# Dense gates by two fp32r passes over an unweighted one-hot, in steps spread beside the next tile's routing

## The edit

The gate of a token is split in two values, the high one rounded to fp32r (`ghi`) and the rest (`rT[:, 3]`). The one-hot of the second operand (`hotB`) stays unweighted and is compared only; that of the first (`hotA`) is weighted twice, with the high value into `hotHi` and with the low one in place. TensorE then takes two fp32r matmuls for each token in place of one f32 matmul. The steps of the first two dense tiles stand two blocks apart, beside the routing of the next tile, and those of the third at every block; for the third VectorE makes `hotHi`. The projected queries are laid out by tile. The split of the dots over the blocks changes, and so do the places of the first loads of the v table.

```diff
@@ -76,10 +76,13 @@
 UR = 8
 
 
-ROUTE_AT = [0, 0, 36, 72]
-ROUTE_U, ROUTE_DOTS = 18, 8
-HOT_AT = [20, 56, 92]
-REST_AT = 108
+ROUTE_AT = [0, 0, 20, 56]
+ROUTE_U, ROUTE_DOTS = [0, 18, 32, 32], [0, 2, 30, 30]
+TURN_AT = [18, 54, 90]
+HOT_AT, HOT_EVERY = [22, 58, 94], [2, 2, 1]
+STEP_AT = [HOT_AT[t] + HOT_EVERY[t] * n for t in range(DT) for n in range(16)]
+REST_AT = STEP_AT[-1] + 1
+COMPARE_AFTER = {STEP_AT[m] - (3 if HOT_EVERY[m // 16] == 2 else 2): m for m in range(16 * DT)}
 EARLY_DOTS = 8
 WQ_EARLY = 3
 WIDE, NARROW = [4, 5, 5, 4, 5], [3, 4, 4, 3, 4]
@@ -89,7 +92,7 @@
 PAIRS = PAIR_AT[-1] + 1
 SOFT_TICK = 33
 AHEAD = 2
-FIRST_DOWN = 113
+FIRST_DOWN, DOWN_EVERY = 115, 2
 CHUNK_T = 32
 CPT = P // CHUNK_T
 CHUNKS_G = TD // CHUNK_T
@@ -100,7 +103,7 @@
 
 
 def lowered_at(t, tick):
-    return ROUTE_AT[t] + share(ROUTE_U, tick)
+    return ROUTE_AT[t] + share(ROUTE_U[t], tick)
 
 
 SOFT_AT = [lowered_at(t, SOFT_TICK) + 1 for t in range(NT)]
@@ -232,13 +235,14 @@
 
         hhi, hlo = at(127, "hhi", [P, DC, TD], F32R), at(139, "hlo", [P, DC, TD], F32R)
         urow = [at(151 + 4 * k if k < 6 else 195 + 4 * (k - 6), f"urow{k}", [P, D])[:] for k in range(UR)]
-        pqT, act_s = at(45, "pqT", [P, PH, TD]), at(57, "act_s", [P, 4, TD])
+        pqT, act_s = at(45, "pqT", [P, DT, PH, P]), at(57, "act_s", [P, 4, TD])
         wqhi0, wqlo0 = at(151, "wqhi0", [P, WQ_EARLY, DC, P], F32R), at(163, "wqlo0", [P, WQ_EARLY, DC, P], F32R)
         wqhi, wqlo = at(29, "wqhi", [P, 2, DC, P], F32R), at(37, "wqlo", [P, 2, DC, P], F32R)
         uraw, uhi, ulo = at(63, "uraw", [P, 4, DC, P]), at(79, "uhi", [P, 4, DC, P], F32R), at(13, "ulo", [P, 4, DC, P], F32R)
-        rT, zr = at(9, "rT", [P, 3, P]), at(11, "zr", [P, 512], F32R)
+        rT, zr, ghi = at(9, "rT", [P, 4, P]), at(11, "zr", [P, 512], F32R), at(0.5, "ghi", [P, P], F32R)
         stage = [at(29, "stage0", [P, NK, CHUNK_T]), at(95, "stage1", [P, NK, CHUNK_T])]
-        hotA, hotB = at(111, "hotA", [P, 2, 8, P]), at(119, "hotB", [P, 2, 8, P])
+        hotA, hotB = at(111, "hotA", [P, 2, 8, P], F32R), at(119, "hotB", [P, 2, 8, P], F32R)
+        hotHi = at(45, "hotHi", [P, 2, 8, P], F32R)
         sco = at(176, "sco", [P, PH, 2, NK])
         pick = sco[:].rearrange("p h c n -> p h (c n)").rearrange("p h (a b) -> p h a b", a=TOPK)
         cand = sco[:].rearrange("p h c n -> p (h c n)")[:, 0:PH * 64].rearrange("p (h n) -> p h n", h=PH)
@@ -372,7 +376,7 @@
 
             def load_g(e, g):
                 sp.dma_start(gring[:, e], gates_d[:, :, bass.ds(4 * g, 4), :]).then_inc(g_in[e], 16)
-            chunk_at = {HOT_AT[c // CPT] + 4 * (c % CPT) + 3: c for c in range(CHUNKS_G)}
+            chunk_at = {STEP_AT[4 * c + 3]: c for c in range(CHUNKS_G)}
             for k in range(4):
                 load_u(k, k)
             for i in range(NK - 4):
@@ -384,7 +388,7 @@
                     store_act((i - 1) % 4, i - 1)
                     if i - 1 in chunk_at:
                         store_gates(chunk_at[i - 1])
-                k, now = divmod(i - FIRST_DOWN, 3)
+                k, now = divmod(i - FIRST_DOWN, DOWN_EVERY)
                 if now == 0 and 0 <= k < 4:
                     if k == 0:
 
@@ -937,7 +941,7 @@
                     for c in range(2):
                         r_ = slice(HD * c, HD * (c + 1))
                         last = mm(psum[:, 4 + 2 * c + h // 4, (h % 4) * P:(h % 4 + 1) * P],
-                                  pqT[r_, h, (t - 1) * P:t * P], keysT[r_, h, :])
+                                  pqT[r_, t - 1, h, :], keysT[r_, h, :])
                         if h % 4 == 3:
                             last.then_inc(s["sco_full"], 1)
 
@@ -964,24 +968,29 @@
                     last = nc.tensor.transpose(psum[:, 2, i * P:(i + 1) * P], routed[:, i, :], ident[:])
                 last.then_inc(s["rT_full"], 1)
 
-            def gates(tt, q, n):
-
-                k, a = n % 2, HOT_AT[tt] // 4
-                step = 4 * q + (16 * tt - 4 * a + n + 1)
-                pe.wait_ge(s["hot_compared"], 8 * q + 2 * (16 * tt - 4 * a + n + 1))
-                pe.wait_ge(s["hotB_ready"], step)
+            def gates(k, step):
+
+                pe.wait_ge(s["hot_compared"], 2 * step)
+                pe.wait_ge(s["hot_hi"], step)
+                pe.wait_ge(s["hot_lo"], step)
 
                 pe.wait_ge(s["g_free"], step)
                 for i in range(8):
-                    last = mm(psum[:, 4 + 2 * k + i // 4, (i % 4) * P:(i % 4 + 1) * P], hotB[:, k, i, :], hotA[:, k, i, :])
+                    o = psum[:, 4 + 2 * k + i // 4, (i % 4) * P:(i % 4 + 1) * P]
+                    mm(o, hotB[:, k, i, :], hotHi[:, k, i, :], True, False)
+                    last = mm(o, hotB[:, k, i, :], hotA[:, k, i, :], False, True)
                 last.then_inc(s["g_full"], 1)
 
             def ups(a, b):
-                if a // 4 < b // 4:
-                    with pe.Fori(a // 4, b // 4) as q:
+                first = min(-(-a // 4) * 4, b)
+                for i in range(a, first):
+                    up(i % 4, i)
+                if first // 4 < b // 4:
+                    with pe.Fori(first // 4, b // 4) as q:
                         for k in range(4):
                             up(k, 4 * q + k)
-                for i in range(b // 4 * 4, b):
+                    first = b // 4 * 4
+                for i in range(first, b):
                     up(i % 4, i)
             pe.sem_inc(s["g_full"], 2)
 
@@ -1002,22 +1011,21 @@
                 last.then_inc(s["pq_full"], 1)
             pe.wait_ge(s["pq_ready"], PH)
             key_scores(1)
-            for t in range(1, NT):
-                a, h = ROUTE_AT[t], HOT_AT[t - 1]
-                if t < NT - 1:
-                    ups(a, h - 4)
-                    key_scores(t + 1)
-                    ups(h - 4, h - 2)
-                else:
-                    ups(a, h - 2)
-                turned(t - 1)
-                up((h - 2) % 4, h - 2)
-                up((h - 1) % 4, h - 1)
-                pe.wait_ge(s["sco_ready"], 4 * min(t + 2, NT))
-                with pe.Fori(h // 4, h // 4 + 4) as q:
+            ups(0, TURN_AT[0] - 2)
+            key_scores(2)
+            ups(TURN_AT[0] - 2, TURN_AT[0])
+            for tt in range(DT):
+                a, every = HOT_AT[tt], HOT_EVERY[tt]
+                if tt == 1:
+                    key_scores(3)
+                turned(tt)
+                ups(TURN_AT[tt], a)
+                pe.wait_ge(s["sco_ready"], 4 * min(tt + 3, NT))
+                with pe.Fori(0, 4 * every) as q:
                     for k in range(4):
-                        gates(t - 1, q, k)
-                        up(k, 4 * q + k)
+                        if k % every == 0:
+                            gates(k // every % 2, 4 // every * q + (16 * tt + k // every + 1))
+                        up((a + k) % 4, 4 * q + (a + k))
             ups(REST_AT, NK - 4)
 
             pe.wait_ge(s["g_free"], 16 * DT + 2)
@@ -1384,14 +1392,27 @@
                 if tt:
 
                     act.wait_ge(s["g_full"], 16 * tt + 2)
-                a_(rT[:], psum[:, 2, 0:3 * P].rearrange("p (r l) -> p r l", r=3), ACT.Copy).then_inc(s["rT_ready"], 1)
-
-            def weigh(n):
-
-                act.wait_ge(s["hot_compared"], 2 * n + 1)
+                a_(rT[:, 0:3, :], psum[:, 2, 0:3 * P].rearrange("p (r l) -> p r l", r=3), ACT.Copy)
+                a_(ghi[:], psum[:, 2, 2 * P:3 * P], ACT.Copy).then_inc(s["rT_ready"], 1)
+
+            def weigh_high(m):
+
+                act.wait_ge(s["hot_compared"], 2 * m + 1)
+                act.wait_ge(s["rT_ready"], m // 16 + 1)
                 for i in range(8):
-                    ins = a_(hotB[:, n % 2, i, :], hotB[:, n % 2, i, :], ACT.Copy, scale=rT[:, 2, 8 * (n % 16) + i:8 * (n % 16) + i + 1])
-                ins.then_inc(s["hotB_ready"], 1)
+                    token = 8 * (m % 16) + i
+                    ins = a_(hotHi[:, m % 2, i, :], hotA[:, m % 2, i, :].bitcast(F32), ACT.Copy,
+                             scale=ghi[:, token:token + 1].bitcast(F32))
+                ins.then_inc(s["hot_hi"], 1)
+
+            def weigh_low(m):
+
+                act.wait_ge(s["hot_hi"], m + 1)
+                act.wait_ge(s["glo_ready"], m // 16 + 1)
+                for i in range(8):
+                    token = 8 * (m % 16) + i
+                    ins = a_(hotA[:, m % 2, i, :], hotA[:, m % 2, i, :].bitcast(F32), ACT.Copy, scale=rT[:, 3, token:token + 1])
+                ins.then_inc(s["hot_lo"], 1)
 
             def stage_gates(n):
 
@@ -1405,7 +1426,7 @@
 
             for h in range(PH):
                 act.wait_ge(s["pq_full"], h + 1)
-                a_(pqT[:, h, :], psum[:, 4 + h % 4, 0:TD], ACT.Copy).then_inc(s["pq_ready"], 1)
+                a_(pqT[:, :, h, :], psum[:, 4 + h % 4, 0:TD].rearrange("p (t l) -> p t l", t=DT), ACT.Copy).then_inc(s["pq_ready"], 1)
                 if WQ_EARLY + 2 <= h + 2 < PH:
                     upper_wq(h + 2)
```

(89 more changed lines are left out.)

## What the kernel has to compute

```python
def peer_ffn(h, wq, keys, u_tab, v_tab):            # h: 512 x 1024, tables: 16384 x 1024, all float32
    q = (hf @ wq).reshape(t, PEER_HEADS, 2, PEER_DKEY // 2)
    scores = jnp.einsum("thcd,hcnd->thcn", q, keys)
    s_top, i_top = lax.top_k(scores, PEER_TOPK)     # 8 heads, 2 x 128 keys, top 16
    cand = s_top[:, :, 0, :, None] + s_top[:, :, 1, None, :]
    cand_idx = i_top[:, :, 0, :, None] * PEER_NKEYS + i_top[:, :, 1, None, :]
    best, pos = lax.top_k(cand.reshape(...), PEER_TOPK)
    eidx = jnp.take_along_axis(cand_idx.reshape(...), pos, axis=-1)
    gates = jax.nn.softmax(best, axis=-1)
    ...
        act = jax.nn.gelu(jnp.einsum("thkd,td->thk", u_tab[ib], xb), approximate=False)
        w = (gb * act)
        return jnp.einsum("thk,thkd->td", w, v_tab[ib])
```

## Baseline

| what | value |
|---|---|
| median of 3 runs | 1528.67 us (1528.45, 1532.06 and 1528.67) |
| span of the profiled execution | 1527.3 us (its own time is not listed apart; the three runs are those above) |
| PE busy | 1488.3 us, 97% |
| DVE busy | 1184.9 us, 78% |
| ACT busy | 699.3 us, 46% |
| chain that ended last | PE 89%, DVE 5%, DMA 3% |
| moved by DMA | 403.00 MB, mean 264 GB/s |

### Profiler output for the unedited kernel

How to read it: one execution, slowest core, us unless ns; L and a number is a source line. 1 busy time by engine, 2 the same in 40 slices (tenths; PEclk the granted TensorE clock), 3 DMA queues, 4 the chain that set the end, 5 groups by cost and what they waited for, 6 DMA issues and landing times.

```text
span 1527.3 us, 23442 instructions
## 1 busy us (share of the span) xinstructions
PE 1488.3 (97%) x7883; PEld 1303.5 (85%) x7883; DVE 1184.9 (78%) x2156; ACT 699.3 (46%) x1235; POOL 308.3 (20%) x296
## 2 busy tenths in 40 slices
PE   7999989988999999999999999999999999999998
PEld 4877755668999999999999999988888888888887
DVE  7454463588998899888998884687878878788885
ACT  5453652123357854578346773433333333333331
POOL 1000100006013211222112242242222222132210
PEclk9999999989999999999999999999999999999999
DMA  7120304027778897689867999899999999999993
GB/s 289 43 70 0 139 0 166 1 111 260 232 240 293 322 357 230 224 317 351 314 224 245 346 363 387 328 386 349 355 323 339 354 321 362 331 377 359 344 353 148
DMA packets 170146, 403.00 MB, mean 264 GB/s; under 512 B 14049, under 2 KB 95969, under 8 KB 168033
## 3 DMA queue, kind: packets, MB, share of 16 engines
q1 hardware_dynamic: 133216, 268.01, 49.0%
q0 software_dynamic: 36864, 134.23, 25.0%
HBM read 347.67 MB, written 54.53 MB: 263 GB/s over the span
## 4 chain that ended last, share of the span: by engine, by line
PE 89%; DVE 5%; DMA 3%; ACT 1%; issue 1%; POOL 1%; SPq 0%; DVEq 0%; ACTq 0%
PE psum L507 55%; PE psum L1037 34%; DMA uraw<-in_uT 2%; DMA urow<-in_u,eidx 1%; POOL urow L485 1%; DMA wring<-in_chunks 0%; DVE urow L1761 0%; DVE ulo L1755 0%; DVE memT L1596 0%; ACT pr L1220 0%; DVE x L1633 0%; DVE sco L1820 0%; PE psum L769 0%; DVE hlo L1743 0%; DVE mstat L1668 0%
## 5 line engine op out<-in xcount | busy, mean ns | idle before, releaser
L507 PE MATMUL psum<-hhi,uhi 128*128 128x384 f32 x1024 | 347.7, 340 | 1.7 <-ACT act_s L1374 1.7
L507 PE MATMUL psum<-hlo,uhi 128*128 128x384 f32 x1024 | 343.0, 335 | 0.0
L1450 ACT ACTIVATE vhi<-vraw 128x1024 fp32r<-128x1024 f32 x128 | 135.9, 1062 | 330.8 <-PE psum L1037 330.8
L485 POOL DMA_INDIRECT urow<-in_u,eidx x128 | 154.9, 1210 | 594.1 <-DVE urow L1761 413.2
L1037 PE MATMUL psum<-vhi,whi 128*128 128x512 f32 x768 | 236.6, 389 | 0.0
L1037 PE MATMUL psum<-vhi,wlo 128*128 128x512 f32 x768 | 236.4, 389 | 0.0
L1037 PE MATMUL psum<-vlo,whi 128*128 128x512 f32 x768 | 236.4, 389 | 0.0
L1957 DVE TENSOR_TENSOR vlo<-vraw,vhi 128x1024 fp32r<-128x1024 f32 x128 | 156.6, 1223 | 77.1 <-ACT vhi L1450 77.1
L485 POOL DMA_INDIRECT urow<-in_v,eidx x120 | 132.3, 1102 | 372.6 <-DVE acc L1963 366.8
L507 PE MATMUL psum<-hhi,ulo 128*128 128x384 f32 x1024 | 199.4, 336 | 3.9 <-DVE ulo L1755 3.9
L507 PEld LDWEIGHTS psum<-hhi,uhi 128*128 128x128 f32 x1024 | 193.1, 189 | 2.8 <-ACT uhi L1367 2.3
(11 more groups left out here) (294 smaller groups left out, 1837.9 us busy)
## 6 DMA issues: line engine op xcount, KB each, us to landing
uraw<-in_uT SPq DMA_DIRECT2D x128, 512.0 KB, 5.6
vraw<-in_v SPq DMA_DIRECT2D x128, 512.0 KB, 6.1
acts_scratch<-act_s SPq DMA_DIRECT2D x128, 192.0 KB, 3.8
gates_scratch<-stage SPq DMA_DIRECT2D x12, 2048.0 KB, 9.9
gring<-gates_scratch SPq DMA_DIRECT2D x32, 768.0 KB, 8.8
aring<-acts_scratch SPq DMA_DIRECT2D x128, 192.0 KB, 6.1
wring<-in_chunks SPq DMA_DIRECT2D x20, 512.0 KB, 5.4
wout<-in_wout SPq DMA_DIRECT2D x1, 4096.0 KB, 12.7
```

The source lines that it names most:

```text
L485: g.indirect_dma_start(urow[k], None, table, bass.IndirectOffsetOnAxis(eidx[:, n % HK:n % HK + 1], 0)).then_inc(row_in[k], 16)
L507: return nc.tensor.matmul(out, lhsT, rhs, start=start, stop=stop)
L1450: a_(vhi[:, k, :], vraw[:, k, :], ACT.Copy).then_inc(s["vhi_ready"], 1)
```

## Measured

The kernel now needs 1.8% more time.

The changed kernel takes 1555.45 us (median of 5 runs, 1554.37 to 1557.91) where the kernel before took 1530.25 us in the same comparison: a ratio of 1.018 (95% interval 1.017 to 1.020). The spans of the profiled executions are 1552.7 and 1527.3 us, 25.4 us apart. That is slower by 1.8%, with 1 well outside the interval, and outside the range that was given.

The account below looks back on a forecast made before the run. TensorE was taken to bound the kernel while the gates are made, with VectorE becoming co-bound. The terms summed as 1528.7 - 31 + 9 + 13 = 1520 us; likeliest 1519 us, between 1499 and 1538.

Parts of the forecast that it names:

- An fp32r matmul of 128 columns costs 0.06 us, so 48 steps save 31 us: Gate steps on TensorE: sixteen fp32r matmuls take about 1.05 us against 1.71, saving some 0.65 us a step, 31 us overall.
- this very case, 0.107 us each: Gate matmuls cost 0.107 us each, nothing saved, VectorE and DMA costs stay: about 1547 us; slower by over 0.3%: 0.22.
- The tail costs 13 us more: Last 16 blocks, behind the gates: 39 dots left, some 35 MB at 378 GB/s, about 93 us instead of 80.
- the 80 us of before: Time the prediction gave the stretch behind the gates in the kernel before, against about 93 us after the change.
- VectorE takes back 9 us: Beside the gates: 18 us of added weighting brings VectorE towards 424 us, co-bound with about 423; 9 us lost.
- The v stage is untouched: The v stage, over a third of the time, was claimed not to change.
- ScalarE has room: While the gates are made, ScalarE does twice the weighting for two tiles but has 289 of 450 us in use.

## Looking back

### Why the prediction was wrong

**The main cause of the measured outcome** is a backlog of gathers behind the gates. Each dot product of tile 0 needs a gather of 0.52 MB; the changed order does only 89 of 128 dots by block 108, where the order before did 110. Beside the third tile's gates DMA then runs at 0.63 of its capacity (0.90 before), and in the 16 blocks after them it is full: 37.9 MB in 97 us at 391 GB/s, against 25.9 MB in 70 us at 371 GB/s, with the table's blocks landing late for TensorE. Of the 26.3 us by which these 16 blocks grew, 20.4 are pauses of TensorE, the longest of 15.3 us; 3.9 are matmuls right behind the pauses, at a granted clock of 0.50 (1.2 GHz); 1.8 are a gate step that the new order puts there. With 21 dots put back ahead of block 108 and all the rest of the change kept, the kernel took 1532.66 us in place of 1555.45. With 19 dots left late in the kernel before and nothing else changed, it took 1548.16 us in place of 1529.49. Both come to about 1 us for each late dot. The main cause of the missing gain is another one, the first of the points below.

Point by point:

- *An fp32r matmul of 128 columns costs 0.06 us, so 48 steps save 31 us.* Wrong, and this term of 31 us alone turns the sign of the sum. A step of sixteen took 1.74 us where eight f32 matmuls took 1.71: nothing was saved (48 x 0.03 = 1.4 us were lost). The 0.06 us was the distance behind the first matmul of a run; all later ones stand 0.11 us apart. The prediction named this very case, 0.107 us each, as the way to end slower, and thought it the less likely one (0.22 for a slower kernel). It put the time for it at 1547 us; its own terms, 1528.7 + 9 + 13, give 1551. Cut to 64 moving columns a matmul still cost 0.11 us, widened to 256 columns 0.12 us: up to 256 columns the number of matmuls, each with a weight load of its own, sets the price. With half of them (the low part left out) the step took 0.84 us.
- *The tail costs 13 us more.* The mechanism was right and the size was off. The changed stretch was well priced (93 us forecast, 96.5 measured; 35 MB forecast, 37.9 moved; the sum left out 8 gathers from the v table, 4.2 MB, that fall there in both kernels). What was wrong is the 80 us of before, for which the prediction shows no row: from block 108 to 124 the kernel before took 70.2 us. Its DMA was busy all that time (0.98), but it did not set the pace, as TensorE paused for 2 us only. So the term is 26.3 us, twice its forecast. The pauses and the lower clock behind them are not in the prediction; it took bytes over rate, and came close. Another 2.3 us come at the start of the v stage; they are absent when the first v loads stand in their old places (69.5 us from block 124 to 125, as before), but the blocks ahead then take 3.7 us more.
- *VectorE takes back 9 us.* It did not, because TensorE's time did not shrink. Up to block 108 the changed kernel gained 3 us: 1.8 of these are the gate step still to come, and the rest is within the scatter, as kernels with this same order took 52.1 to 56.3 us for the first 12 blocks (53.7 in this profile, 56.5 before). With half of the gate matmuls left out 14 of 43 us were lost and VectorE was busy for 88.9 of 90 us, so some such term would have been due had the matmuls been cheap; which engine took it is not shown.
- *The v stage is untouched.* Right but for the 2.3 us at its start: between block 125 and the end both kernels take the same time to 0.1 us.
- *ScalarE has room.* Right: 774.7 us busy in place of 699.3, and from 455 to 908 us the trace shows no wait of TensorE for it.

In sum, from the profiles: -3.2 us at block 108, +26.3 us to block 124, +2.3 us at the start of the v stage, together 25.4 us, the difference of the two spans. With the 21 dots back in the earlier blocks the change is all but neutral (ratio 1.0019, 3 us slower), as a gate step that costs the same would have it.

The placing of the first v loads, which hold SyncE's queue for 8 to 11 us in the trace, was tried as a rival: with it alone put back the kernel took 1556.86 us, as without. A v load held the queue for 9.4 us in that run too, ahead of a table load, so the holding is a part of the way by which the late gathers delay TensorE; its share was not measured.

### What to carry to other kernels

Count small matmuls, not their columns. At 128 moving columns two fp32r matmuls with separate weight loads were no cheaper than one f32 matmul (1.74 against 1.71 us for eight), and fp32r matmuls of 64, 128 and 256 columns cost the same to a tenth. Price one by the middle of a run of its like, never by the distance behind the run's first. To gain here, one matmul would have to carry both halves of the gate side by side in 256 moving columns; that was not built, and when half of the matmuls were left out a third of the time freed was lost again to other engines.

When work moves off a busy engine's schedule, follow the transfers that hang on it. Eight buffers tie each gather to a dot, so a dot delayed is 0.52 MB delayed; ask whether the place where it lands still has DMA capacity. And a DMA share of 1.00 in one stretch does not say that DMA sets its pace: look how long the bounding engine pauses there before a time is worked out from it (2 us of 70 before, 22 of 97 after).

### What the runs showed of the hardware

- Start to start, fp32r matmuls with their own weight load at a granted clock of 1.00 took 0.11 us with 64 and with 128 moving columns, 0.12 us with 256, and 0.17 us with 384 (from 0.33 us records 0.17 us apart). The kernel before had the hint for f32, in sixteen records of two columns in 1.84 us, also 0.11 us each:

```profile
171.13 1.84 PE L507 MATMUL psum<-halves,qsq 128*128 128x2 f32 x16
```

  The Trainium skill, page "TensorE: Matmul & The Clock Gate", section "Wait — 56ns, not 53.3ns?", gives about 56 ns for 128 columns at full clock, measured with bf16, and a floor of about 25 ns. The traces here do not agree for fp32r with a weight load for each matmul: 111 ns for the same size, and the measurement decides. Whether it is the weight load (its records stand 0.11 us apart too) or another cost of each instruction was not separated; matmuls that share one load were not tried.
- DMA held 390 to 392 GB/s over stretches of 73 to 97 us, a third to a half of it gathers; the stage's time followed the bytes: 28.6 MB in 73 us, 35.5 in 91, 37.9 in 97. The Trainium skill, page "DMA: Bandwidth & Descriptors", section "Bandwidth", gives each of two cores that stream from one memory domain about 358 GB/s, and 425 GB/s to a core alone in transfers of 16 MB. The traces here, of one core alone, agree: they lie between the two.
- With DMA at 1.00, issuing one transfer of 192 KB held SyncE's queue for 10.9 us, where the median of such issues is 0.3 us, and the next table load waited behind it. With the first v loads moved, one of 512 KB held it for 9.4 us instead and the time stayed; with the late bytes gone the longest was 7.5 us and TensorE waited 1.6 us at most.
- After a pause of 15.3 us TensorE's granted clock was 0.50 (1.2 GHz) and matmuls of 384 columns started 0.32 us apart in place of 0.17; from 985 us on it was back at 0.99 to 1.00.
